# Rope tables in the weight queue, small vectors first, last norm's statistics on ScalarE, last key quarter in halves

**Profiler page.** The page is one execution under the profiler, slowest core; times in us unless marked ns, Lnnn a source line. Parts: engine busy times, 40 slices in busy tenths (PEclk is TensorE's granted clock), DMA queues, the critical chain, the costliest instruction groups (busy, mean ns, idle before and its releaser), DMA issues.

```text
span 1554.9 us, 19861 instructions; the slowest of 8 cores (1525.4 to 1554.9 us)
## 1 busy us (share of the span) xinstructions
PE 1360.5 (87%) x7430; PEld 659.3 (42%) x7430; DVE 695.5 (45%) x1236; ACT 322.2 (21%) x540; POOL 79.2 (5%) x98
## 2 busy tenths in 40 slices
PE   0344459999988999999999999999999999999992
PEld 0122135556644445444444444444444444444440
DVE  0001057788757657482333221343112333214998
ACT  0000036656655002731000111000111000110111
POOL 2000000000000000000000000000000000000322
PEclk9855679999999999999999999999999999999996
DMA  9999935767656996379643342533425244258111
GB/s 180 204 199 203 203 76 109 148 125 122 129 144 116 248 179 115 74 137 173 112 98 65 68 95 55 102 62 75 89 55 109 55 81 82 55 95 176 55 82 81
DMA packets 24926, 179.93 MB, mean 116 GB/s; under 512 B 3200, under 2 KB 10112, under 8 KB 14208
## 3 DMA queue, kind: packets, MB, share of 16 engines
q0 software_dynamic: 14832, 153.59, 52.3%
q1 hardware_dynamic: 10000, 25.07, 4.9%
HBM read 311.26 MB, written 8.39 MB: 206 GB/s over the span
## 4 chain that ended last, share of the span: by engine, by line
PE 72%; DMA 9%; DVE 8%; another core or an unknown queue 4%; issue 4%; ACT 2%; DVEq 0%; POOL 0%; ACTq 0%; SPq 0%; POOLq 0%
PE psd L339 30%; PE ps L339 28%; PE ps L479 6%; DMA regW<-w_in 3%; DVE regA L984 3%; DMA regW<-w_ada 3%; DMA regA<-x_tm 2%; PE ps L347 2%; PE ps L439 1%; DVE regD L979 1%; ACT regD L328 1%; DMA regW<-w_ff 1%; DVE regD L623 1%; PE ps L664 1%
## 5 line engine op out<-in xcount | busy, mean ns | idle before, releaser
L339 PE MATMUL psd<-regC,regW 128*128 128x512 bf16 x1072 | 238.2, 379 | 0.0
L339 PE MATMUL ps<-regC,regW 128*128 128x512 bf16 (+1 forms) x1072 | 234.8, 376 | 3.5 <-ACT regC L328 2.4
L328 ACT ACTIVATE regD<-ps 128x512 f32<-128x512 f32 (+1 forms) x91 | 57.0, 627 | 521.1 <-PE ps L339 511.2
L339 PEld LDWEIGHTS ps<-regC,regW 128*128 128x128 bf16 x1072 | 104.4, 98 | 128.4 <-issue 7.3
L339 PEld LDWEIGHTS psd<-regC,regW 128*128 128x128 bf16 x1072 | 104.8, 98 | 127.3 <-issue 1.6
L967 DVE TENSOR_TENSOR regW<-regD 128x512 bf16<-128x512 f32 x64 | 44.3, 692 | 179.6 <-ACT regD L328 179.6
L339 PE MATMUL ps<-regW,regB 128*128 128x512 bf16 x512 | 121.0, 379 | 0.0
L339 PE MATMUL ps<-regW 128*128 128x512 bf16 x512 | 121.0, 379 | 0.0
L339 PE MATMUL psd<-regW,regB 128*128 128x512 bf16 x448 | 105.8, 379 | 0.0
L339 PE MATMUL psd<-regW 128*128 128x512 bf16 x448 | 105.8, 379 | 0.0
L984 DVE TENSOR_TENSOR regA<-regA,regD 128x512 f32<-128x512 f32 x96 | 92.7, 965 | 10.3 <-DVE regD L979 0.5
(11 more groups left out here) (152 smaller groups left out, 1538.7 us busy)
## 6 DMA issues: line engine op xcount, KB each, us to landing
regW<-w_ff POOLq DMA_DIRECT2D x31, 2048.0 KB, 12.9
regW<-w_ada POOLq DMA_DIRECT2D x24, 2048.0 KB, 22.4
regW<-w_in POOLq DMA_DIRECT2D x7, 2048.0 KB, 16.7
regA<-x_tm SPq DMA_DIRECT2D x8, 1024.0 KB, 27.2
regW<-w_out POOLq DMA_DIRECT2D x4, 2048.0 KB, 18.9
regC<-xT POOLq DMA_DIRECT2D x12, 640.0 KB, 34.5
y<-regA SPq DMA_DIRECT2D x7, 1024.0 KB, 3.9
regB<-xT POOLq DMA_DIRECT2D x4, 640.0 KB, 41.3
```

The source lines that it names most:

```text
L328: return e.activation(out=out_ap, in_=in_ap, func=func, **kw)
L339: ins = te.matmul(ps_ap, lhsT=l, rhs=r, start=(i == 0), stop=(i == n - 1))
```

**Timings so far.**

- median of three runs: 1560.9 us (1551.22 to 1776.32)
- profiled execution, its own time / span of the slowest core: 1556.46 / 1554.9 us
- spans of cores 0 to 7: 1553.0, 1526.1, 1554.7, 1526.0, 1554.9, 1538.6, 1552.3, 1525.4 us
- busy on the slowest core: TensorE, VectorE, ScalarE, GpSimd: 87%, 45%, 21%, 5%
- 176 to 209 us (33 us): TensorE / VectorE busy, DMA share: 0.37 us / 2.77 us, 0.89
- 1460 to 1525 us (65 us): TensorE / VectorE / ScalarE / GpSimd busy: 64.78 / 60.19 / 9.19 / 19.22 us
- 1525 to 1552 us (27 us): TensorE / VectorE / ScalarE / GpSimd busy: 0 / 24.49 / 2.50 / 5.41 us

**Reference program.**

```python
mod = adaln(c, w_ada, b_ada)                      # silu(c) @ w_ada: six vectors of 2048
h_ctx = modulate(ctx, mod_c[:, 0], mod_c[:, 1])
k_ctx, v_ctx = context_kv(h_ctx, w_in)
h = modulate(x, mod[:, 0], mod[:, 1])             # x * (1 + scale) + shift
q, k, v, u, g = split(h @ w_in)                   # 1024 | 256 | 256 | 1024 | 1024 columns
q, k = axial_rope(q, rope), axial_rope(k, rope)
attn = windowed_attention(q, k, v, k_ctx, v_ctx, sink)
gm = gelu(u) * (w_s @ layer_norm(gelu(g), gln_g, gln_b) + b_s)   # in chunks of 128 positions
mix = concat([attn, gm]) @ w_out
x = layer_norm(ALPHA * x + mod[:, 2] * mix, ln1_g, ln1_b)
ff = square(relu(modulate(x, mod[:, 3], mod[:, 4]) @ w_ff1)) @ w_ff2     # 8192 wide
x = layer_norm(ALPHA * x + mod[:, 5] * ff, ln2_g, ln2_b)
```

**Change tried.** The two rope tables move from SyncE's queue, where they waited for block 10 of `HT`, to GpSimd's, behind the last adaLN weight of the first stage and ahead of the query weight. `SINK8`, `GCOL`, `BCOL` are loaded at the very start in the first group of SyncE's queue; `b_s` goes to GpSimd's queue, and `SELB` is the first behind block 14. The last quarter of the keys is added in two halves of two blocks. In the last norm, tiles 0 to 6 no longer use `bn_stats` on VectorE: ScalarE sums each column block and then the centred squares, and VectorE applies both factors in two passes; GpSimd's addition is gone. Tile 7 keeps `bn_stats`, and its reciprocal comes behind the first pass.

```diff
+        cload(SINK8, sink.partition_broadcast(128))
+        cload(GCOL, gln_gT)
+        cload(BCOL, gln_bT)
...
-            for t in range(NKP):
-                mm_part(PSB[t].ap, [(HT[k].ap[:, t * 128:(t + 1) * 128], Wkv.ap[:, k, :]) for k in range(4 * q, 4 * q + 4)],
-                        [Wkv] + HT[4 * q:4 * q + 4], PSB[t], q == 0, q == 3)
-        cload(ROPEC, ropeC.rearrange("(t p) d -> p t d", p=128), grp="r", after=[HT[10]])
-        cload(ROPES, ropeS.rearrange("(t p) d -> p t d", p=128), grp="r")
+            for ks in ((range(4 * q, 4 * q + 4),) if q < 3 else ((12, 13), (14, 15))):
+                for t in range(NKP):
+                    mm_part(PSB[t].ap, [(HT[k].ap[:, t * 128:(t + 1) * 128], Wkv.ap[:, k, :]) for k in ks],
+                            [Wkv] + [HT[k] for k in ks], PSB[t], q == 0, ks[-1] == 15)
+        cload(ROPEC, ropeC.rearrange("(t p) d -> p t d", p=128), "gpsimd", grp="r")
+        cload(ROPES, ropeS.rearrange("(t p) d -> p t d", p=128), "gpsimd", grp="r")
         Wq0 = wload("win", 0)
...
-        cload(BCOL, gln_bT, grp="b", after=[HT[14]])
-        cload(BB, b_s.partition_broadcast(128), grp="b")
-        cload(SINK8, sink.partition_broadcast(128), grp="b")
-        cload(GCOL, gln_gT, grp="b")
-        cload(SELB, selb, grp="b")
+        cload(BB, b_s.partition_broadcast(128), "gpsimd", grp="bb")
+        cload(SELB, selb, grp="b", after=[HT[14]])
...
-            if p == 3:
+            if p == 3 and t == NT - 1:
                 ln_part(t, n)
+            elif p == 3:
+                act(JUNK.ap[:, 0:512], xb.ap, AF.Identity, [xb], [JUNK, ST[t]], accum=ST[t].ap[:, n:n + 1])
+
+        def ln2_mean(t):
+            mv, st = MV[t], ST[t]
+            vec(lambda e: e.tensor_reduce(out=mv.ap[:, 0:1], in_=st.ap[:, 0:4], axis=AX.X, op=ALU.add), [st], [mv])
+            vec(lambda e: e.tensor_scalar(out=mv.ap[:, 1:2], in0=mv.ap[:, 0:1], scalar1=-1.0 / D, scalar2=None, op0=ALU.mult), [mv], [mv])
+            act(JUNK.ap, Xall.ap[:, t, :], AF.Square, X[t] + [mv], [JUNK, st], bias=mv.ap[:, 1:2], accum=st.ap[:, 4:5])
 
         def ln2_finish(t):
-            ln_rstd(t)
-            mv = MV[t]
+            mv, st = MV[t], ST[t]
             if t < NT - 1:
-                vec(lambda e: e.scalar_tensor_tensor(out=mv.ap[:, 5:6], in0=mv.ap[:, 0:1], scalar=-1.0, in1=mv.ap[:, 4:5], op0=ALU.mult, op1=ALU.mult), [mv], [mv])
...
-                act(xs, xs, AF.Identity, X[t] + [mv], X[t], bias=mv.ap[:, 5:6], scale=mv.ap[:, 4:5])
-
-                def rest():
-                    vec(lambda e: e.tensor_tensor(out=xp, in0=xp, in1=LN2G, op=ALU.mult), X[t] + LNP[0:8], X[t])
-                    P.add("gpsimd", lambda e: e.tensor_tensor(out=xp, in0=xp, in1=LN2B, op=ALU.add), X[t] + LNP[8:16], X[t])
-                    dma("sync", y[t * 128:(t + 1) * 128, :], xs, "out", "group", reads=X[t])
-                return rest
-            for c0, c1 in ((0, 2), (2, 4)):
+                vec(lambda e: e.tensor_scalar(out=mv.ap[:, 2:3], in0=st.ap[:, 4:5], scalar1=1.0 / D, scalar2=EPS, op0=ALU.mult, op1=ALU.add), [st], [mv])
+                act(mv.ap[:, 3:4], mv.ap[:, 2:3], AF.Sqrt, [mv], [mv])
+                sub, op = mv.ap[:, 1:2], ALU.add
+            else:
+                sub, op = mv.ap[:, 0:1], ALU.subtract
+            parts = ((0, 4),) if t < NT - 1 else ((0, 2), (2, 4))
+            for i, (c0, c1) in enumerate(parts):
...
-                vec(lambda e, xs=xs, g=g: e.scalar_tensor_tensor(out=xs, in0=xs, scalar=mv.ap[:, 0:1], in1=g, op0=ALU.subtract, op1=ALU.mult),
+                vec(lambda e, xs=xs, g=g: e.scalar_tensor_tensor(out=xs, in0=xs, scalar=sub, in1=g, op0=op, op1=ALU.mult),
                     X[t][c0:c1] + [mv] + LNP[0:8], X[t][c0:c1])
+                if i == 0:
+                    ln_rstd(t)
                 vec(lambda e, xs=xs, b=b: e.scalar_tensor_tensor(out=xs, in0=xs, scalar=mv.ap[:, 4:5], in1=b, op0=ALU.mult, op1=ALU.add),
...
+                if mean is not None:
+                    ln2_mean(mean)
+                    mean, fin = None, mean
+                if n == 2 and t < NT - 1:
+                    mean = t
```

More of the change, by code:

```diff
@@ L286, in build_program @@
         assert PM[0].lo + 8192 <= OB[1].hi
+        JUNK = mk("JUNK", "D", PM[0].lo, BF16, [2048])
         IDB = dmk("IDB", BF16, [128])
@@ L988, in ln2_finish @@
         def ln2_finish(t):
-            ln_rstd(t)
-            mv = MV[t]
+            mv, st = MV[t], ST[t]
             if t < NT - 1:
-                vec(lambda e: e.scalar_tensor_tensor(out=mv.ap[:, 5:6], in0=mv.ap[:, 0:1], scalar=-1.0, in1=mv.ap[:, 4:5], op0=ALU.mult, op1=ALU.mult), [mv], [mv])
-                xs = Xall.ap[:, t, :]
-                xp = xs.rearrange("p (a b) -> p a b", b=256)
-                act(xs, xs, AF.Identity, X[t] + [mv], X[t], bias=mv.ap[:, 5:6], scale=mv.ap[:, 4:5])
-                def rest():
-                    vec(lambda e: e.tensor_tensor(out=xp, in0=xp, in1=LN2G, op=ALU.mult), X[t] + LNP[0:8], X[t])
-                    P.add("gpsimd", lambda e: e.tensor_tensor(out=xp, in0=xp, in1=LN2B, op=ALU.add), X[t] + LNP[8:16], X[t])
-                    dma("sync", y[t * 128:(t + 1) * 128, :], xs, "out", "group", reads=X[t])
-                return rest
@@ L1054, in build_program @@
                 order += [(n, t) for t in range(2, NT) for n in (0, 1, 3, 2)]
-                fin, rest = None, None
+                mean, fin = None, None
                 for n, t in order:
                     ffn2_group(p, n, t, W2[n])
-                    if rest is not None:
-                        rest()
-                        rest = None
                     if fin is not None:
-                        rest = ln2_finish(fin)
+                        ln2_finish(fin)
                         fin = None
[L1064 to L1067, removed]
+                    if mean is not None:
[3 more added lines that the diff above has]
+                        mean = t
+                if fin is not None:
+                    ln2_finish(fin)
+                ln_var(NT - 1)
+                ln2_finish(NT - 1)
         P.finalize()
```

**Predicted.** Two stretches of the slowest core were taken to carry the sum: the first stage's sine-table wait and VectorE's backlog at the end. 1560.9 - 32 - 17 = about 1512 us; predicted 1510, range 1496 to 1528.

**After the run.** Run time went down by 2.7%.

The changed kernel took 1514.7 us (median; 1512.95 its lowest) against 1559.11 us: a ratio of 0.9728, 95% interval 0.9676 to 0.9779, or 42 us by the ratio. (The largest times of both kernels come from disturbed executions, which the ratio leaves out.) The profiled execution took 1515.89 us, and its cores now end within 12 us of each other, 1502.5 to 1514.3, where they were 29.5 us apart.

The account below looks back on a forecast made before the run.

Parts of the forecast that it names:

- The early wait: First stage, slowest core: TensorE stands while VectorE waits for the sine table; tables in the weight queue free 34.8 us, 32 counted.
- the small vectors and the halves: Early loads and last key quarter: halving that quarter gives 1 or 2 us, contained in the 32; no vector gain counted.
- The other side: First stage into attention: tables delay other loads, gate vectors starve, 35 us of waiting move with some 20 more; about 1565 us.
- The tail: After the last matmul: without GpSimd's addition slowing VectorE's adds no backlog forms, so the end comes 17 us sooner.

**Why the prediction was right.**

The forecast was 1510 us, from a wait of 34.8 us in the first stage (32 counted) and a tail 17 us shorter; 1514.7 us were measured. Both mechanisms held. On the slowest core the last matmul ends 26.4 us earlier and the tail behind it is 14.2 us shorter, against the 32 and 17 of the forecast.

**The early wait, forecast 32 us: right.** The slowest core's TensorE stood 34.8 us between its eighth and ninth key tile, because VectorE needed the sine table and that landed 77.6 us after its issue, while the DMA engines were busy with weights. In the weight queue the table is there (162.6 us) before the first rope product can start (165.7). With the two tables alone moved the kernel took 28.6 us less (ratio 0.9817), and in the whole change attention starts 33.6 us earlier on the slowest core. This is the main cause of the outcome. The move does two things at once, and they were not run apart: the sine table is issued 16.5 us earlier (111.5 instead of 128.0 us on the slowest core, since it no longer waits for block 10), and it takes 51.1 us instead of 77.6. By an estimate from these numbers, the earlier issue alone, at 77.6 us, would have brought it at 189.1 us and left over 20 us of the wait. The Trainium skill ("DMA: Bandwidth & Descriptors", Queues, rings and completion order) says that a DMA engine takes turns between queues at the end of packets; no run here shows the turns themselves. What the traces show is that in SyncE's queue the same 640 KB took 45.2 to 79.2 us on the eight cores of one execution, and 46.7 to 51.1 us in the weight queue.

**That the small vectors and the halves add little: right, but the forecast did not see what the vectors do.** Only the halves were counted, at 1 or 2 us; no gain of theirs shows, since the first rope product starts at 161.8 to 166.2 us with them and at 162.9 to 164.7 with the tables alone moved. The measured parts, 28.6 us for the tables and 15.0 us for the norm, already make up the whole 42 us, so in the full change the rest adds nothing that can be measured. Yet with the tables back in SyncE's queue and all else changed, the kernel was still 28 us faster than before (ratio 0.982, 0.9755 to 0.9885), of which the norm explains 15. The sine table's wait was then 14.4 to 23.5 us on seven cores and 37.2 on one, where the old loads gave 38.9 to 47.3 on 17 of 24 cores. So the other early edits look like a second cure of the same wait, and the two do not add. Of these edits the vectors' move is the one that can bring a load in earlier; it was not run apart from the halves, and how it acts is open.

**The other side, gate vectors starving behind the weights: too pessimistic.** With the tables alone moved, the longest wait of a core for the last small vector was 9.29 us, and with the whole change there is none on VectorE. The context tokens, 22.75 us under way, set the start of attention instead.

**The tail, forecast 17 us: the mechanism right, the size 2 to 3 us too large.** From the last matmul to the end the slowest core needed 30.1 us before and 15.9 after; the new norm alone took 15.0 us off the kernel (ratio 0.9904). The missed term, some 2 us, is the tile before the last: its two passes of 2.35 us fall just where the last matmul ends, so that VectorE starts the last two column blocks 2.0 us late. That GpSimd's addition was the larger part of the old backlog is shown: with that one line on VectorE and all statistics left there, the residual adds fell from a mean of 1511 ns to 693, and the end came 21.3 us after the last matmul. The rest, down to 16, is what the statistics on ScalarE and the two merged passes bring together; they were not parted. The Trainium skill ("SBUF — State Buffer", Who interferes with whom) says that a VectorE instruction with two SBUF inputs contends with a GpSimd instruction that reads SBUF, and (Summary: rules for kernel authors) that the second one to issue blocks until the first finishes. The trace agrees: the add that began at 1537.91 us ended at 1542.40, 0.55 us after GpSimd's addition (1537.35 to 1541.85), where a free one takes 0.69.

**What was not forecast: part of the gain is lost on the way.** On the slowest core attention is 33.6 us earlier, the last matmul only 26.4. Of these 7.2 us the last MLP pass takes 1.7: its last weight block now comes late on all eight cores (1.6 to 3.5 us of standing, none before), and issuing the final norm's two vectors behind it took the stand to 0.6 us or less. The vectors alone are not the cause, since they stood beside that block before as well. The cores issued it over 29.6 us then and within 15.4 now, and with only GpSimd's addition moved to VectorE, where they issued it within 12.5 us, all eight stood 0.4 to 2.2 us. So loads of the cores that coincide are a candidate, but no run was made for that, and the cause of this 1.7 us stays open. The other 5.5 us lie in the gating stage and the output projection, where TensorE was granted 0.94 of its clock over 74 us instead of 0.99 over 71 and waited 17.8 us in all, in the two stages together, instead of 16.0; this differs from core to core in one execution (the gating stage takes 70.8 us on three cores and 73.9 on this one), and it stays open.

**What to carry to other kernels.**

Put a table that an engine needs at a known moment into the queue that brings the weights, at its place in the order of need: a second queue is no express lane when the first one is full (45.2 to 79.2 us for the same 640 KB here, against 46.7 to 51.1). Look at every core, since half of them were served well. In a tail, compare the passes per tile of each engine with the matmuls' period, and look for one instruction in a group whose duration is far above its fellows': an addition moved to an idle engine can cost the busy engine more than it saves (26.2 us against 16.0 here). Changes that may cure the same wait must not be summed: measure each alone.

**What the runs showed of the hardware.**

- The same 640 KB transfer in SyncE's queue beside the weight stream took 72.4 to 80.4 us to land on 17 of 24 cores (three kernels) and 45.2 to 59.7 on seven. With `b_s` in GpSimd's queue and three small vectors loaded at the very start (524 KB in all, before that issued more than 30 us after it) it took 47.3 to 57.0 us on seven of eight cores and 70.2 on one. That later loads delay an earlier transfer is not shown: its issue was already some 5 us shorter then.
- In the changed kernel a 2 MB weight block beside two 1 MB vector loads landed in 17.9 to 19.8 us over the eight cores, and in 15.6 to 16.8 us without them, although they were issued after it. In the kernel before it landed in 13.1 to 16.3 us with them beside it.
- After a stand of 3.47 us on core 3 TensorE's next eight matmuls took 2.89 us instead of 1.89, and its granted clock over 1385 to 1400 us was 0.89, part of it at the lower of its two levels (1.2 GHz). The pass grew by 5.3 us on that core: a short wait can cost more than its length. Stands of 2.07 to 2.37 us were followed by the same on three cores, one in each of three kernels (first eight matmuls 3.10 to 3.56 us, granted clock 0.54 to 0.58 over the first 3 to 4 us), while after 2.14 and 2.31 us on two others they took 1.89 at a clock of 1.00.
